# Where the projection blocks of a hybrid encoder layer run: five per pair of heads inside the attention, instead of three

**Profile.** How to read it: one execution, slowest core, us unless ns; L and a number is a source line. 1 busy time by engine, 2 the same in 40 slices (tenths; PEclk the granted TensorE clock), 3 DMA queues, 4 the chain that set the end, 5 groups by cost and what they waited for, 6 DMA issues and landing times. The chain is left out here.

```text
span 1835.3 us, 20247 instructions
## 1 busy us (share of the span) xinstructions
PE 1631.7 (89%) x7889; PEld 1319.2 (72%) x7889; DVE 1029.7 (56%) x1003; ACT 880.8 (48%) x1020; POOL 392.1 (21%) x266
## 2 busy tenths in 40 slices
PE   6999998889898899699899898299999999999990
PEld 5788886667776688566688687288888777877770
DVE  5100001566555565476543432889888888888872
ACT  5311112455554332354411322278787777777762
POOL 2222222342222242145333000101111111111110
PEclk8999999999999999899899899599999999999995
DMA  5323222000111111273432342589999999999965
GB/s 151 91 91 96 92 69 36 24 22 21 29 47 47 35 52 41 84 203 104 140 110 76 126 138 89 231 309 390 370 378 361 366 354 367 352 355 363 346 207 201
DMA packets 164506, 319.45 MB, mean 174 GB/s; under 512 B 27952, under 2 KB 104880, under 8 KB 155200
## 3 DMA queue, kind: packets, MB, share of 16 engines
q1 hardware_dynamic: 152320, 290.93, 45.2%
q0 software_dynamic: 9216, 16.81, 3.7%
q10 hardware_dynamic: 2880, 10.49, 1.4%
HBM read 292.90 MB, written 42.04 MB: 183 GB/s over the span
## 5 line engine op out<-in xcount | busy, mean ns | idle before, releaser
L2402 DVE TENSOR_TENSOR weights_lo<-weights_raw,weights_hi 128x2048 fp32r<-128x2048 f32 x192 | 438.1, 2292 | 89.6 <-ACT weights_hi L2343 89.3
L2343 ACT ACTIVATE weights_hi<-weights_raw 128x2048 fp32r<-128x2048 f32 x192 | 366.7, 1917 | 118.3 <-DMA weights_raw<-in_w 64.8
L250 PE MATMUL ps<-h_hi,w_hi 128*128 128x512 f32 x768 | 311.2, 405 | 1.2 <-PEq L735 1.2
L250 PE MATMUL ps<-h_lo,w_hi 128*128 128x512 f32 x768 | 305.8, 398 | 0.0
L250 PE MATMUL ps<-h_hi,w_lo 128*128 128x512 f32 x768 | 305.6, 398 | 0.0
L445 POOL TENSOR_TENSOR w_lo<-w_raw,w_hi 128x1024 fp32r<-128x1024 f32 x48 | 117.2, 2442 | 386.1 <-ACT w_hi L441 385.5
L250 PEld LDWEIGHTS ps<-h_hi,w_lo 128*128 128x128 f32 x768 | 145.5, 189 | 35.6
L250 PEld LDWEIGHTS ps<-h_hi,w_hi 128*128 128x128 f32 x768 | 146.4, 191 | 33.2 <-issue 1.3
L2320 POOL DMA_INDIRECT sum_rows<-y_out,gather_src x32 | 61.6, 1926 | 502.9 <-ACT y_out L2356 502.9
L250 PEld LDWEIGHTS ps<-h_lo,w_hi 128*128 128x128 f32 x768 | 146.2, 190 | 31.7
L2473 PE MATMUL ps<-weights_hi,x_hi 128*128 128x512 f32 x512 | 162.2, 398 | 0.0
(11 more groups left out here) (321 smaller groups left out, 2698.8 us busy)
## 6 DMA issues: line engine op xcount, KB each, us to landing
weights_raw<-in_w SPq DMA_DIRECT2D x256, 512.0 KB, 6.7
weights_raw<-in_w SPq DMA_DIRECT2D x64, 1024.0 KB, 13.0
w_raw<-in_w_in SPq DMA_DIRECT2D x48, 512.0 KB, 4.0
row_sums<-a_rows SPq DMA_DIRECT2D x8, 1024.0 KB, 7.9
gate<-gate_rows SPq DMA_DIRECT2D x16, 512.0 KB, 4.3
gate_rows<-stage ACTq DMA_DIRECT2D x10, 512.0 KB, 2.6
x_all<-in_x SPq DMA_DIRECT2D x8, 512.0 KB, 7.1
silu_z<-stage ACTq DMA_DIRECT2D x8, 512.0 KB, 2.6
```

The lines of the kernel that those rows point to most:

```text
L250: ins = pe.matmul(out[n], a, b[n], start=opens, stop=closes)
L2343: act.activation(weights.hi[:, s, :, :], weights.raw[:, r, :, :], ACT.Copy).then_inc(w_hi_done[s], 1)
L2402: dve.tensor_tensor(weights.lo[:, s, :, :], weights.raw[:, r, :, :], weights.hi[:, s, :, :].bitcast(F32), ALU.subtract).then_inc(w_lo_done ...
```

**Timings so far.**

- median of 3 runs: 1838.27 us (1834.18 to 1839.91)
- the profiled execution: 1837.03 us, span 1835.3 us
- TensorE busy: 1631.7 us, 89%
- VectorE busy: 1029.7 us, 56%
- ScalarE busy: 880.8 us, 48%
- GpSimd busy: 392.1 us, 21%
- mean granted TensorE clock: 0.952

**Computes.**

```python
h = rmsnorm(x, norm_mix_g)
proj = h @ w_in
q, k, v, f_logit, z, xbc, dt_raw, g_attn, g_ssd = jnp.split(proj, IN_SPLITS, axis=-1)
y_attn = forgetting_attention(q, k, v, f_logit + b_f)        # 8 heads of 64, causal, blocks of 128
...
merged = sigmoid(g_attn) * (y_attn @ w_br_attn) + sigmoid(g_ssd) * (y_ssd @ w_br_ssd)
```

**Change tried.** Twenty blocks instead of twelve are projected inside the attention, five for each pair of heads, and sixteen instead of twenty-four in the first stage. The eight that move are gates; fourteen of the sixteen gate blocks are now late. Every unit's fill is four steps. The order of the late blocks is q, v, k and two gates in pairs 0 and 1, and five gates in pairs 2 and 3. GpSimd's low parts and the queue's loads follow the new count.

```diff
-FILL_STEPS = 12 * 2 * KT
-FILL = ((4,), (2, 2), (2, 4, 2), (2, 2, 2, 2))
+LATE_PER_PAIR = 5
+FILL_STEPS = LATE_PER_PAIR * (HEADS // 2) * 2 * KT
+FILL = ((4,), (4, 4), (4, 4, 4), (4, 4, 4, 4))
...
         def arrived(eng, i):
 
             if i >= RING:
-                eng.wait_ge(emptied, 6 * (i - 1))
+                eng.wait_ge(emptied, 2 * (late.index(("k", i)) + 1))
...
             for n in range(len(late)):
-                if n % 3 == 0 and n // 3 + 1 < PAIRS:
+                pair = n // LATE_PER_PAIR
+                if n % LATE_PER_PAIR == 0 and pair + 1 < PAIRS:
                     for s in range(2):
-                        sp.wait_ge(f_lo_done, 2 * (n // 3) + s + 1)
-                        load(n // 3 + 1, s)
+                        sp.wait_ge(f_lo_done, 2 * pair + s + 1)
+                        load(pair + 1, s)
...
             def body(i, last):
-                weights.low(pool, first + 3 * i + 1)
-                weights.low(pool, first + 3 * i + 2)
-                pool.wait_ge(weights.lo_done, first + 3 * i + 3)
+                b = first + LATE_PER_PAIR * i
+                for k in range(1, 4):
+                    weights.low(pool, b + k)
+                pool.wait_ge(weights.lo_done, b + 4)
                 if not last:
                     twins(i + 1, 0)
-                weights.low(pool, first + 3 * i + 3)
-                pool.wait_ge(weights.lo_done, first + 3 * i + 4)
+                for k in range(4, LATE_PER_PAIR + 1):
+                    weights.low(pool, b + k)
+                pool.wait_ge(weights.lo_done, b + LATE_PER_PAIR + 1)
                 if not last:
                     twins(i + 1, 1)
...
-                late = [(kind, i) for i in range(RING, heads) for kind in "qvk"]
-                late += [("gate", g) for g in range(2 * KT - (3 * heads - len(late)), 2 * KT)]
-                gates_now = 2 * KT - sum(kind == "gate" for kind, _ in late)
+                gates_late = LATE_PER_PAIR * heads - 3 * (heads - RING)
+                gate_no = iter(range(2 * KT - gates_late, 2 * KT))
+                late = []
+                for pair in range(heads):
+                    own = [(kind, pair + RING) for kind in "qvk"] if pair + RING < heads else []
+                    late += own + [("gate", next(gate_no)) for _ in range(LATE_PER_PAIR - len(own))]
+                gates_now = 2 * KT - gates_late
```

**Forecast.** TensorE was taken to set the end in both touched stages. From 1838 us, 23 us of covered waits and 8 us of clock came off and 4 us of new waits were added: 1811 us, range 1797 to 1825 us.

**After the run.** Faster: a run takes 1.7% less time than it did.

| | before | after |
|---|---|---|
| median, first comparison | 1839.09 us (4 runs) | 1806.91 us (4 runs, 1804.09 to 1810.88) |
| ratio | | 0.983, 95% interval 0.9808 to 0.9851 |
| median, second comparison | 1838.16 us (17 runs) | 1808.51 us (5 runs, 1806.67 to 1811.24) |
| ratio | | 0.9841, 95% interval 0.982 to 0.9861 |
| the profiled execution | 1837.03 us, span 1835.3 us | 1804.09 us, span 1802.3 us |

The change takes 30 to 32 us off. The profiled execution of the changed kernel was the quickest of its four.

What follows compares the result with a forecast made beforehand.

Steps and rivals of the forecast that it cites:

- The price in the first stage: First stage: TensorE never stops, 0.232 us a matmul, so eight projection blocks fewer take away 89 us.
- The idle time that the longer fill covers: Attention: four-step fills remove about 80% of 29 us of TensorE waits for probability transposes and added rows, 23 us.
- The wait that was to stay: Attention, mostly after a pair's last unit: 6.0 us waiting for the transposed probabilities' low part, no fill behind, stays.
- The clock: Attention: granted clock 0.96 loses some 3 us per pair, about 11 us in four; 8 us comes back.
- The new waits: Attention: fill bank emptied every two units, ScalarE gets 18 us more, next weights' low part comes late; 4 us added.
- the way to a slower kernel: Attention: ScalarE late to the fill bank, 39 handovers at 1.2 us, 47 against 31 us, about 1854 us; slower 0.04.
- The sum: Whole kernel: 1838 - 23 - 8 + 4 = 1811 us; chance of faster 0.91.

**Why the prediction was right, and where its reasons missed.**

The forecast was 1811 us, 1797 to 1825 us, from 1838 us before; measured were 1806.91 and 1808.51 us. The main cause, as forecast: the eight blocks save their full price in the first stage and pay only part of it in the attention, where longer fills cover waits of TensorE and its clock stays up. Measured: 89.3 us saved, 64.0 us paid, and of the 25.3 us between them 17.4 us are idle time that is gone and 7.9 us busy time at half clock that is gone. With the eight blocks computed in both places the first stage ended at 310.65 us, as before, the attention took 376.6 us, as after, and the kernel 1900.48 us, 61 us more than before.

- **The price in the first stage.** It was put at 89 us, from 0.232 us a matmul in a stretch where TensorE never stops. The stage ends 89.3 us earlier and TensorE is still busy for 174.78 of 175.00 us.
- **The idle time that the longer fill covers.** It was put at 80% of the 29 us of waits for probabilities and added rows, 23 us. Those waits fell from 28.9 to 7.0 us, by 21.9 us. That it is the place of the steps that does it was shown from both sides: with 80 steps a pair but two again in the units of two query groups at which large waits had stood, the kernel took 1828.8 us, 21.9 us more than the changed one; with no block moved but four steps in just those units, taken from two other groups, the kernel before came down to 1824.02 us and its attention by 10.7 us. So 10.7 of the 25.3 us can be had by the place of the steps alone, which the forecast did not consider.
- **The wait that was to stay.** The 6.0 us for the low part of the transposed probabilities have no fill behind them; they are 6.6 us now.
- **The clock.** A gain of 8 us was put in for it, from 0.96 granted; 7.9 us came in one pair of traces (busy time rose by 81.4 us for work that took 89.3 us in the first stage), and 88.9 - 82.9 = 6.0 us in a second pair. It is not a term of its own, as the sum has it: in the run with the blocks in both places three slow stretches added 2.9 us of busy time to the same attention, its idle time fell by 3.3 us, and its length stayed. The slow stretches stand at waits of 1.6 to 2.7 us and do not follow the share of work. With the same blocks but the large waits back, the granted clock of the pairs was 0.96 and 0.97 for 1.00 and busy time 10.2 us longer, but three of the six slow stretches there stood behind 1.8 us waits that the changed kernel has as well; how much of the clock hangs on the removed waits stays open. The Trainium skill, TensorE: Matmul & The Clock Gate, section "HAM oscillation — how this bites in real kernels", takes the extra time as the time at the low clock times (1 - 1.2/2.4), half of it. By that rule the attention before, 8% of 313.1 us at the low clock, would have lost 12.5 us, and the attention after, 2% of 377.1 us, 3.8 us, a gain of 8.7 us as an estimate. The granted clocks in it are rounded, which leaves it open by some 3 us; the clock records of the traces themselves sum to 23.9 us at the low clock before and 10.2 us after, which by the same rule makes 6.8 us. The traces agree, with 7.9 and 6.0 us against it.
- **The new waits.** They were put at 4 us and came to 3.5 us, but half of the reason given missed. The low part of the next weights, expected about when the fill would want it, was never waited for: in pair 2 it was there at 431.20 us (428.83 + 2.37) and the fill that needs it began at 433.77 us. All of the new waits are for ScalarE to empty the fill bank; that their sum came out near 4 us is in part luck. The timeline of ScalarE in pair 1 of the kernel after shows why it is late for the fill at 384.47 us (start, duration, engine, line, operation, output and inputs):

```profile
379.76 1.05 ACT L1004 ACTIVATE q_split<-y_attn 64x1024 fp32r<-64x1024 f32 x1
380.71 1.05 ACT L1005 ACTIVATE k_twice<-kv 64x1024 fp32r<-64x1024 f32 x1
381.78 1.05 ACT L1007 ACTIVATE k_rest<-f_cur 1x1024 fp32r<-1x1024 f32 x1
382.95 0.80 ACT L987 ACTIVATE probs<-ps,neg_max 128x640 f32<-128x640 f32 x1
...
383.74 0.59 ACT L1027 ACTIVATE gate_stage<-ps 128x512 f32<-128x512 f32 x1
```

  The operands of the next pair, 3 us of ScalarE, and an exponential stand ahead of the evacuation. This happens at one or two places of a pair and costs 0.3 to 0.9 us each time, not 1.2 us at each of 39 handovers, as the way to a slower kernel had it.
- **The sum.** 23 + 8 - 4 = 27 us was forecast and 25.3 us is what the two changed stages show in the traces: 21.9 + 7.9 - 3.5 us, less 0.6 us for the low part of the probabilities and 0.5 us for the split of the values, which leaves 25.2 us. The medians differ by 32.2 us in one comparison and 29.7 us in another. The rest lies in code that the change does not touch: the experts at the end took 643.5 and 640.8 us in two traces of the kernel before and 637.3 and 641.8 us in two of the kernel after, so part of it is scatter. The convolution's stretch ahead of them took 567.7 and 569.1 us before, and 566.3 and 565.1 us after. Some 4 us have no cause that a run here shows.

**What to carry to other kernels.**

Work moved from a stage that is full into one with idle time costs there only what exceeds the idle time that it covers, so count the waits and where they stand: here 89 us of matmuls cost 64 us. The place of each piece matters as much as the amount; four steps in place of two at two of the eight query groups of a pair, taken from two others, took 16 us off with no block moved at all, 10.7 us of them in that stage. Where TensorE's clock falls behind waits, removing a wait may bring some of the slow time after it as well as its own length. But count the two together: a slow stretch ahead of a wait shortens the wait.

**What the runs showed of the hardware that was not expected.**

- Waits of TensorE of only 1.6 to 2.7 us were followed by half clock for up to six fill matmuls of 512 columns, 0.43 us apart for 0.23 us. It is not certain at each wait: of the waits of 2.1 to 2.2 us in one trace before, the ones that end at 451.04 and 505.82 us are followed by it, and the one that ends at 429.98 us is not. Behind the three 1.8 us waits at the ends of pairs it came in none of two traces of the changed kernel and at all three in the run with the blocks in both places.
- At full clock matmuls of 512 columns in fp32r start 0.233 us apart, in the first stage and in the attention alike. The Trainium skill, TensorE: Matmul & The Clock Gate, section "Wait — 56ns, not 53.3ns?", has 215.7 ns for 512 columns warm and 426.7 ns cold. The cold figure agrees with the 0.43 us of the trace; the warm one is 7% under the 0.233 us, and the measurement decides.
- The experts' stage, the same code and data, varied between 637.3 and 643.5 us over seven traces of five kernels, which is a fifth of the gain measured here.
